# Fused adaLN, bidirectional HGRN2 and short-convolution layer: two weight loads move to ScalarE's queue, a head-weight request and the gate bounds move up, own affines move one job back

## The chip, the cores and the metric

The kernel runs on all eight NeuronCores of one Trainium2 chip, one program with different data on each core. The metric is the device time of the slowest core, in microseconds (us), as the median of several runs. The profile shows one execution; the rows are those of core 2, the slowest, where nothing else is said.

## The reference, cut to what matters

Each of four samples has 4096 latent tokens of width 1024 and a context of 256 tokens. The layer modulates a normalised input, projects it, runs two linear recurrences and a convolution side by side, and projects back:

```
shift, scale, gate = split(silu(c) @ w_ada + b_ada)        # and the same from c_ctx
h  = rmsnorm(x) * norm_w * (1 + scale) + shift              # 4096 x 1024
hc = rmsnorm(ctx) * norm_w * (1 + scale_c) + shift_c        # 256 x 1024
p  = h @ w_in;  pc = hc @ w_in[:, :HG_COLS]
f  = lb + (1 - lb) * sigmoid(z)      # lb: softmax over two logits, for each direction
k  = 1 - f;  S_t = diag(f_t) S_{t-1} + k_t v_t^T            # forward and backward, 8 heads of 128
y  = concat(rmsnorm(q . S) * onorm_w * silu(g), conv branch) @ w_out
out = rmsnorm(x + gate * y, final_norm_w)
```

The factor 1 - lb is a sigmoid of a difference of logits. It is called the gate bound here: the kernel holds it as `oml`, and its negative as `noml`.

## The kernel before, in words

A core works on one half of one sample. Its own 2048 tokens are in four blocks of 512 (`x_own`). Of the other 2048 tokens (`x_pre`, four blocks) and of the context it only needs the recurrent state that they leave. So there are two stages.

**Stage P** (functions `stageP_sp`, `stageP_pe`, `stageP_act`, `stageP_dve`, `stageP_pool`, one for each engine, synchronised by hand with semaphores) computes those states. It does three things side by side.

First, the modulation. `w_ss` holds shift and scale weights in eight pieces of 1 MB, one per 128 columns. Pieces 0, 2 and 4 go through TensorE (`ada`, L292), pieces 1, 3, 5, 6 and 7 through VectorE as products with an accumulator (`product`, L424). `columns` (L413, L414) and `products_done` (L430, L431) turn the sums into `modsb` and `gvec`, the bias and scale of the affine. VectorE waits for the small tensors `badafm` and `normw` (semaphore `d_misc`) before its first product. ScalarE needs `cv` to form `sc2`, which TensorE's `ada` reads.

Second, the preparation of nine blocks, in the order pre 3, 2, 1, 0, context, own 3, 2, 1, 0 (numbered p = 0 to 8). For each of its eight 128-row groups j: ScalarE squares (L342), TensorE sums the squares (L280), ScalarE forms the reciprocal root once for a block (`rstds`, L349 and L351), VectorE multiplies (`mult`, L408), and ScalarE applies scale and bias and writes bf16 (`affine`, L364).

Third, 48 jobs (n = 0 to 47). A job takes one head and one prepared block: gate projection `p_z` (L317), for most jobs also the value projection `p_v` (L327), a sigmoid on ScalarE (`s_sgp`, L389), f on GpSimd (L528), a scan and the key product on VectorE (L456, L459, L447), a turn of the keys on TensorE (L257) with its copy (`s_kts`, L439), and the outer product (L270). The first 24 jobs run block by block, the last 24 in threes: the last pre block (512 wide), then both directions of the context (256 wide). In job n VectorE and TensorE also do late parts of jobs n - 1 to n - 3. Weights are loaded for each head (`w_pa`, wait `d_pa{h}` in the first eight jobs; of head 0 the value half has a semaphore of its own, `d_pv0`).

The order of the work is written out by hand. `sq_jobs` says in which job the squares of a block are done, `ma_jobs` in which job the multiplications and the affines are done. In a job of ScalarE the order is sigmoid, squares, copy of the values (L397), affines, `rstds`. In a job of VectorE it is copy, scan, keys, `mult`, and sometimes a product for the context's modulation.

Loads are asked for on two queues. SyncE (SP, L212 to L246) asks for the conditioning row, the four quarters of block 0, `cv`, piece 0, `badafm` and `normw`, pieces 1 to 7 (piece 7 in two halves), `lbl` (the logits of the gate bounds), `onw` and `convw`. It then waits for `d_pa2` before it asks for block 1, and for `d_pa5` before block 2 and the later ones, each of which also waits for the affines of the block whose buffer it takes. GpSimd (L514 to L518, L538 to L539) asks for `w_pa`, with a cast to bf16 on the way: the gate half of head 0 when piece 4 has landed, the value half and heads 1 to 3 when the first half of piece 7 has, and heads 4 to 7 one by one ahead of f in jobs 0 to 3. ScalarE asks for nothing.

The gate bounds are formed last in the setup: VectorE takes the difference of logits (L482) after the products of piece 7, ScalarE the sigmoid (L378) after the affines of block 0, VectorE the negative (L484). Job 0's sigmoid and f wait for them.

**Stage C** then works on the own tokens (L703 and L710 are its projections); the change touches nothing in it. Its first matmul needs stage P's jobs to be nearly done.

The waits that start the requests for `w_pa`, and the place of the affines in a job:

```
e.wait_ge(S["d_ss7"], 16)        # L516: first half of piece 7, then d_pv0 and heads 1 to 3
for p, j in at_job(ma_jobs, n):  # ScalarE, L398; VectorE has the same list for mult
    affine(p, j)
```

Of the kernel before, what the change touches and what calls it, by code (L numbers as in the profile page):

```python
# [8 lines left out]
AF = mybir.ActivationFunctionType  # L9
ALU = mybir.AluOpType  # L10
# [16 lines left out]
def build(cfg):  # L27
    D, NH, NCC, KD, NM = cfg.D, cfg.NH, cfg.NCC, cfg.KD, cfg.NM
# [13 lines left out]
    wss_d = dt("w_ss", [KD, 128, 2 * D])  # L42
# [16 lines left out]
    with ExitStack() as es:  # L59
# [70 lines left out]
        ma_jobs = {1: [6, 6, 6, 6, 6, 6, 7, 7], 2: [12, 12, 13, 13, 14, 14, 15, 15], 3: [16, 16, 17, 17, 18, 18, 19, 19], 4: [20, 20, 21, 21, 22, 22, 23, 23],  # L130
                   5: [25, 25, 26, 27, 28, 28, 29, 30], 6: [32, 33, 34, 34, 35, 36, 37, 37], 7: [39, 40, 41, 42, 43, 43, 44, 45]}
        cx_order = [6, 7, 1, 3, 5]
        cx_jobs = [1, 2, 3, 4, 8, 9, 10, 11, 13, 14]

        def at_job(jobs_of, n):
            return [(p, j) for p in jobs_of for j in range(KD) if jobs_of[p][j] == n]
# [74 lines left out]
        def stageP_sp(e):  # L211
# [16 lines left out]
            def load_ss(j):  # L228
                if j < KD - 1:
                    e.dma_start(out=piece[j].rearrange("p a k c -> p (a k c)"), in_=wss_d[j, :, :]).then_inc(S[f"d_ss{j}"], 16)  # L230
                else:
                    e.dma_start(out=piece[j][:, 0].rearrange("p k c -> p (k c)"), in_=wss_d[j, :, 0:D]).then_inc(S[f"d_ss{j}"], 16)
                    e.dma_start(out=piece[j][:, 1].rearrange("p k c -> p (k c)"), in_=wss_d[j, :, D:2 * D]).then_inc(S[f"d_ss{j + 1}"], 16)
            load_x(0)
            e.dma_start(out=cv[:].rearrange("p a b -> p (a b)"), in_=cvec_d[:, :]).then_inc(S["d_c"], 16)
            for j in range(KD):
                load_ss(j)
                if j == 0:
                    e.dma_start(out=badafm[:], in_=badafm_d[:, :]).then_inc(S["d_misc"], 16)
                    e.dma_start(out=normw[:], in_=normw_d[:, :]).then_inc(S["d_misc"], 16)  # L240
            e.dma_start(out=lbl[:].rearrange("p a b c -> p (a b c)"), in_=lbl_d[:, :]).then_inc(S["d_lbl"], 16)
            e.dma_start(out=onw[:], in_=onw_d[:, :]).then_inc(S["d_misc2"], 16)
# [92 lines left out]
        def stageP_act(e):  # L335
# [17 lines left out]
            def affine(p, j):  # L353
# [7 lines left out]
                if p == 0:  # L361
# [3 lines left out]
                             scale=gvec[:, j, which:which + 1], bias=modsb[:, j, which:which + 1]).then_inc(S["a_ev"], 1)  # L365

            e.wait_ge(S["p_cb"], 1)
            for i in range(4):
# [3 lines left out]
            for j in range(KD):  # L372
                squares(0, j)
            rstds(0)
            for j in range(KD):
                affine(0, j)
            e.wait_ge(S["v_lb"], 1)
            e.activation(out=oml[:], in_=lbd[:], func=AF.Sigmoid, scale=-1.0).then_inc(S["a_lb"], 1)  # L378
            e.wait_ge(S["v_lb"], 2)
            e.wait_ge(S["g_ones"], 5)  # L380
            for n in range(NJ):
# [10 lines left out]
                if own:  # L392
# [4 lines left out]
                    e.activation(out=vt[i % 3][:, 0:N // 128, :], in_=pb[2][:, 0:N].rearrange("p (a b) -> p a b", b=128), func=AF.Copy).then_inc(S["a_vt"], 1)  # L397
                for p, j in at_job(ma_jobs, n):  # L398
                    affine(p, j)
# [4 lines left out]
        def stageP_dve(e):  # L404
# [57 lines left out]
            e.scalar_tensor_tensor(out=nb[:], in0=badafm[:, KD:2 * KD], scalar=1.0, in1=normw[:], op0=ALU.add, op1=ALU.mult).then_inc(S["v_nb"], 1)  # L462
            e.wait_ge(S["v_nb"], 1)
            for j in (1, None, 3, 5, 6, 7):
                if j is None:
                    for i in range(KD):
                        mult(0, i)
                    columns(0)
                    products_done(1, 0)
                    continue  # L470
                product(j, 0, 0)
                product(j, 1, 0)
                if j == 3:
                    columns(2)
                    products_done(3, 0)
                if j == 6:
                    columns(4)
                    products_done(5, 0)
                    products_done(6, 0)
            products_done(7, 0)  # L480
            e.wait_ge(S["d_lbl"], 16)
            e.tensor_tensor(out=lbd[:], in0=lbl[:, :, 0, :], in1=lbl[:, :, 1, :], op=ALU.subtract).then_inc(S["v_lb"], 1)  # L482
            e.wait_ge(S["a_lb"], 1)
            e.tensor_scalar(out=noml[:], in0=oml[:], scalar1=-1.0, scalar2=None, op0=ALU.mult).then_inc(S["v_lb"], 1)  # L484
            e.wait_ge(S["g_ones"], 5)
# [24 lines left out]
        def stageP_pool(e):  # L510
# [4 lines left out]
            e.dma_start(out=wpa[:, 0, 0].rearrange("p b c -> p (b c)"), in_=wpa_d[0, :, 0:KD * 128], max_dma_last_dim=4096).then_inc(S["d_pa0"], 16)  # L515
            e.wait_ge(S["d_ss7"], 16)  # L516
            e.dma_start(out=wpa[:, 0, 1].rearrange("p b c -> p (b c)"), in_=wpa_d[0, :, KD * 128:2 * KD * 128], max_dma_last_dim=4096).then_inc(S["d_pv0"], 16)
            for h in range(1, 4):  # L518
                load_pa(h)
# [1062 lines left out]
```

## Time and profile before

| | before |
|---|---|
| time, median of 3 runs | 929.39 us (929.07 to 929.49) |
| the profiled execution | 930.98 us |
| its span on core 2, from the first to the last instruction | 929.9 us |
| spans of the eight cores | 929.6, 923.3, 929.9, 923.7, 926.6, 923.0, 924.6, 927.7 us |
| TensorE busy | 873.3 us (94%) |
| VectorE, ScalarE, GpSimd busy | 668.9, 543.4, 376.9 us |
| bytes moved by DMA on core 2 | 87.99 MB |

The span is what the profile accounts for; 1.08 us of the profiled execution lie around it. That execution was 1.6 us above the median of the unprofiled runs, so differences are worked out inside the span and then taken off the median. Stage P ends near 244 us on core 2.

### The profile page before, as it was taken

The page shows a single profiled execution, that of the slowest core. Times are in us where ns is not written, and L with a number is a line of the kernel's source. Part 1 is how long each engine was busy: PE and PEld are TensorE (multiplying, and loading weights), DVE is VectorE, ACT ScalarE, POOL GpSimd, SP SyncE. Part 2 cuts the span into 40 slices and gives each one's busy share as a digit, 9 for nine tenths or more (in the row PEclk, how much of TensorE's full clock was granted, in tenths as well). Part 3 has the DMA queues.
Part 4 walks back from the last instruction along what each step waited for, and adds up shares of the span by engine and source line. Part 5 has one row for each costly group of instructions (what it writes and reads, how often), then busy time and mean ns, then how long its engine had stood idle before and what let it go on. Part 6 is the DMA issues. An engine that isn't in the chain of part 4 may idle for free.

```text
span 929.9 us, 21848 instructions; the slowest of 8 cores (923.0 to 929.9 us)
## 1 busy us (share of the span) xinstructions
PE 873.3 (94%) x6439; PEld 512.8 (55%) x6548; DVE 668.9 (72%) x1274; ACT 543.4 (58%) x918; POOL 376.9 (41%) x563
## 2 busy tenths in 40 slices
PE   6887999878989999999999999999999999999996
PEld 3764667665645555555555555555555555544443
DVE  0765888777796888888777777777777777655534
ACT  4326688876676566666656666666666656422222
POOL 1121333222334355355455455455455445343442
PEclk9999999999999999999999999999999999999998
DMA  8798569531311143143153143143143334435342
GB/s 250 227 174 205 156 146 202 121 92 48 137 41 68 23 75 53 24 74 53 24 75 53 24 75 53 24 74 53 24 75 53 69 63 78 129 98 163 137 159 113
DMA packets 62997, 87.99 MB, mean 95 GB/s; under 512 B 37537, under 2 KB 37537, under 8 KB 61857
## 3 DMA queue, kind: packets, MB, share of 16 engines
q1 hardware_dynamic: 48066, 57.22, 21.2%
q0 software_dynamic: 14816, 29.36, 19.2%
q8 instruction: 57, 0.93, 0.4%
q14 instruction: 58, 0.48, 0.2%
HBM read 99.15 MB, written 8.39 MB: 116 GB/s over the span
## 4 chain that ended last, share of the span: by engine, by line
PE 65%; DMA 7%; ACT 7%; issue 7%; DVE 6%; POOL 6%; SPq 1%; DVEq 0%; ACTq 0%; POOLq 0%
PE pb L703 45%; PE pb L710 6%; PE pb L327 4%; DMA s_wpa<-w_pa 4%; PE pb L317 4%; DMA s_wzb<-w_ss 3%; POOL s_wh L1401 3%; ACT s_hT_own L988 2%; PE pb L744 1%; POOL s_hT_own L1401 1%; DVE s_Ep L456 1%; POOL s_fp L528 1%; PE pb L280 1%; DVE s_xt L408 1%; DVE s_wh L1227 1%
## 5 line engine op out<-in xcount | busy, mean ns | idle before, releaser
L703 PE MATMUL pb<-s_hT_own,s_wh 128*128 128x512 bf16 x994 | 234.8, 379 | 4.5 <-DVE s_u L1199 1.8
L703 PE MATMUL pb<-s_hT_own,s_wc 128*128 128x512 bf16 x1017 | 235.6, 379 | 2.0
L703 PEld LDWEIGHTS pb<-s_hT_own,s_wc 128*128 128x128 bf16 x1024 | 98.4, 98 | 110.1 <-issue 2.0
L703 PEld LDWEIGHTS pb<-s_hT_own,s_wh 128*128 128x128 bf16 x1024 | 97.4, 98 | 110.2 <-issue 4.3
L1347 POOL TENSOR_TENSOR s_ymixT<-s_acc,s_cgt 128x512 bf16<-128x512 f32 x32 | 40.7, 1273 | 209.0 <-DVE s_acc L1170 209.0
L528 POOL TENSOR_SCALAR s_fp<-s_sgp,s_noml 128x512 f32<-128x512 f32 (+1 forms) x48 | 42.2, 880 | 141.2 <-ACT s_sgp L389 131.3
L937 ACT ACTIVATE s_sg<-pb 128x512 f32<-128x512 f32 x64 | 38.2, 597 | 88.3 <-PE pb L703 88.3
L924 ACT ACT_TABLE_LOAD x32 | 41.1, 1283 | 67.8 <-PE pb L703 67.7
L317 PE MATMUL pb<-s_hTp,s_wpa 128*128 128x512 bf16 x230 | 62.7, 396 | 9.7 <-ACT s_hTp L364 3.5
L1067 DVE SCALAR_TENSOR_TENSOR s_UG<-s_UG,s_rG,pb 128x128 f32<-128x128 f32 x120 | 41.6, 346 | 40.1 <-POOL s_SpG L1335 27.1
L1053 DVE SCALAR_TENSOR_TENSOR s_UF<-s_UF,s_rF,pb 128x128 f32<-128x128 f32 x120 | 41.7, 347 | 38.3 <-POOL s_SpF L1322 21.2
L1356 POOL TENSOR_SCALAR s_sg<-s_sg,s_nhoml,s_homl 128x512 f32<-128x512 f32 x64 | 54.9, 859 | 32.5 <-ACT s_sg L937 29.0
L327 PEld LDWEIGHTS pb<-s_wpa,s_hTp 128*128 128x128 bf16 x1024 | 61.0, 99 | 11.4 <-issue 4.9
L327 PE MATMUL pb<-s_wpa,s_hTp 128*128 128x128 bf16 x1024 | 63.7, 221 | 3.5 <-DMA s_wpa<-w_pa 2.2
L710 PE MATMUL pb<-s_wh,s_hT_own 128*128 128x128 bf16 x1024 | 62.4, 219 | 0.0
L782 PE MATMUL pb<-s_hT_own,s_ymixT 128*128 128x512 bf16 x250 | 60.5, 379 | 0.3
L710 PEld LDWEIGHTS pb<-s_wh,s_hT_own 128*128 128x128 bf16 x1024 | 58.6, 98 | 0.7
L1395 POOL TENSOR_SCALAR s_acc<-s_u,s_convw 128x512 f32<-128x512 f32 x32 | 36.2, 1133 | 52.6 <-DVE s_u L1199 52.6
L1112 DVE TENSOR_TENSOR_SCAN s_BB<-s_scanmask,s_BB 128x260 f32<-128x260 bf16 x64 | 51.1, 798 | 0.0
L1111 DVE TENSOR_TENSOR_SCAN s_BB<-s_scanmask,s_BB 128x260 f32<-128x260 bf16 x64 | 47.4, 741 | 3.5 <-ACT s_BB L945 3.5
L1322 POOL TENSOR_SCALAR s_SpF<-s_UF,s_rF 128x128 bf16<-128x128 f32 x120 | 47.9, 413 | 3.7 <-DVE s_UF L1053 2.9
L913 ACT ACTIVATE s_EP<-s_BB 128x512 f32<-128x512 f32 x64 | 40.2, 627 | 11.2 <-DVE s_BB L1112 10.6
(185 smaller groups left out, 1679.7 us busy)
## 6 DMA issues: line engine op xcount, KB each, us to landing
s_wh<-w_hd POOLq DMA_DIRECT2D x8, 1280.0 KB, 9.9
s_xt<-x_pre SPq DMA_DIRECT2D x16, 512.0 KB, 10.5
s_wc<-w_cv POOLq DMA_DIRECT2D x8, 1024.0 KB, 8.7
s_xt<-x_own SPq DMA_DIRECT2D x16, 512.0 KB, 4.3
s_hT_own<-x_res SPq DMA_DIRECT2D x11, 512.0 KB, 3.7
out<-s_wc SPq DMA_DIRECT2D x10, 512.0 KB, 2.8
s_ymixT<-w_ga SPq DMA_DIRECT2D x8, 512.0 KB, 6.1
s_wpa<-w_pa POOLq DMA_DIRECT2D x7, 512.0 KB, 21.0
```

Source lines behind the costliest of these rows:

```text
L317: mm = e.matmul(pb[n % 2][:, 0:N], lhsT=wpa[:, h, 0, j, :] if d == 0 else wzb[:, h, j, :], rhs=hT[:, j, 0:N], start=(j == 0), stop=(j == K ...
L327: mm = e.matmul(pb[2][:, i * 128:(i + 1) * 128], lhsT=hT[:, j, i * 128:(i + 1) * 128], rhs=wpa[:, h, 1, j, :], start=(j == 0), stop=(j == ...
L528: e.tensor_scalar(out=fp[n % 2][:, f0:f0 + N], in0=sgp[n % 2][:, 0:N], scalar1=noml[:, d, h:h + 1], scalar2=1.0, op0=ALU.mult, op1=ALU.add ...
L703: mm = e.matmul(bank[:, :], lhsT=w[:, j, :], rhs=hT_own[:, b, j, :], start=(j == 0), stop=(j == KD - 1))
L710: mm = e.matmul(bank[:, x * 128:(x + 1) * 128], lhsT=hT_own[:, b, j, x * 128:(x + 1) * 128], rhs=w[:, 4, j, :], start=(j == 0), stop=(j == ...
L782: mm = e.matmul(bank[:, :], lhsT=ymixT[:, mi, i * 128:(i + 1) * 128], rhs=wo4[mi // 4][:, mi % 4, hf * HALF:(hf + 1) * HALF], start=(k == ...
L1053: e.scalar_tensor_tensor(out=UF[:, v % 4, :], in0=cur, scalar=rF[n % 2][:, c % 4:c % 4 + 1], in1=PPF[:, (c % 4) * 128:(c % 4 + 1) * 128], ...
L1067: e.scalar_tensor_tensor(out=UG[:, v % 4, :], in0=cur, scalar=rG[hd % 2][:, c:c + 1], in1=PPG[:, (c % 4) * 128:(c % 4 + 1) * 128], op0=ALU ...
L1111: e.tensor_tensor_scan(out=X0, data0=scanmask[:, :], data1=X0, initial=0.0, op0=ALU.mult, op1=ALU.subtract).then_inc(S["v_sc2"], 1)
L1112: e.tensor_tensor_scan(out=X1, data0=scanmask[:, :], data1=X1, initial=0.0, op0=ALU.mult, op1=ALU.add).then_inc(S["v_sc2"], 1)
L1322: e.tensor_scalar(out=SpF[:, c, :], in0=cur, scalar1=rF[n % 2][:, c % 4:c % 4 + 1], scalar2=0.0, op0=ALU.mult, op1=ALU.add).then_inc(S["g_ ...
L1356: e.tensor_scalar(out=sg[:, k, :], in0=sg[:, k, :], scalar1=nhoml[:, d, hd:hd + 1], scalar2=homl[:, d, hd:hd + 1], op0=ALU.mult, op1=ALU.a ...
```

## The change

The diff does five things. Pieces 0 and 1 of `w_ss` are asked for by ScalarE as its first instructions, not by SyncE. `lbl` is asked for right behind block 0, ahead of `cv`; `badafm` and `normw` now stand behind piece 2. GpSimd asks for the value half of head 0 at piece 5 and for heads 1 to 3 at piece 6. The difference of logits, the sigmoid and the negative are formed early: ahead of the products, ahead of the affines of block 0, and ahead of the product of piece 5. The affines of blocks p = 5, 6 and 7 (own 3, 2, 1) run one job later than their multiplications.

```diff
+        af_jobs = {p: [n + (p >= 5) for n in ma_jobs[p]] for p in ma_jobs}
...
             def load_ss(j):
-                if j < KD - 1:
+                if 2 <= j < KD - 1:
...
-                else:
+                elif j == KD - 1:
...
             load_x(0)
+            e.dma_start(out=lbl[:].rearrange("p a b c -> p (a b c)"), in_=lbl_d[:, :]).then_inc(S["d_lbl"], 16)
             e.dma_start(out=cv[:].rearrange("p a b -> p (a b)"), in_=cvec_d[:, :]).then_inc(S["d_c"], 16)
-            for j in range(KD):
+            for j in range(2, KD):
                 load_ss(j)
-                if j == 0:
+                if j == 2:
                     e.dma_start(out=badafm[:], in_=badafm_d[:, :]).then_inc(S["d_misc"], 16)
                     e.dma_start(out=normw[:], in_=normw_d[:, :]).then_inc(S["d_misc"], 16)
-            e.dma_start(out=lbl[:].rearrange("p a b c -> p (a b c)"), in_=lbl_d[:, :]).then_inc(S["d_lbl"], 16)
...
+            for j in range(2):
+                e.dma_start(out=piece[j].rearrange("p a k c -> p (a k c)"), in_=wss_d[j, :, :]).then_inc(S[f"d_ss{j}"], 16)
             e.wait_ge(S["p_cb"], 1)
...
             rstds(0)
+            e.wait_ge(S["v_lb"], 1)
+            e.activation(out=oml[:], in_=lbd[:], func=AF.Sigmoid, scale=-1.0).then_inc(S["a_lb"], 1)
             for j in range(KD):
                 affine(0, j)
-            e.wait_ge(S["v_lb"], 1)
-            e.activation(out=oml[:], in_=lbd[:], func=AF.Sigmoid, scale=-1.0).then_inc(S["a_lb"], 1)
...
-                for p, j in at_job(ma_jobs, n):
+                for p, j in at_job(af_jobs, n):
                     affine(p, j)
...
             e.wait_ge(S["v_nb"], 1)
+            e.wait_ge(S["d_lbl"], 16)
+            e.tensor_tensor(out=lbd[:], in0=lbl[:, :, 0, :], in1=lbl[:, :, 1, :], op=ALU.subtract).then_inc(S["v_lb"], 1)
...
+                if j == 5:
+                    e.wait_ge(S["a_lb"], 1)
+                    e.tensor_scalar(out=noml[:], in0=oml[:], scalar1=-1.0, scalar2=None, op0=ALU.mult).then_inc(S["v_lb"], 1)
...
             products_done(7, 0)
-            e.wait_ge(S["d_lbl"], 16)
-            e.tensor_tensor(out=lbd[:], in0=lbl[:, :, 0, :], in1=lbl[:, :, 1, :], op=ALU.subtract).then_inc(S["v_lb"], 1)
-            e.wait_ge(S["a_lb"], 1)
-            e.tensor_scalar(out=noml[:], in0=oml[:], scalar1=-1.0, scalar2=None, op0=ALU.mult).then_inc(S["v_lb"], 1)
...
-            e.wait_ge(S["d_ss7"], 16)
+            e.wait_ge(S["d_ss5"], 16)
             e.dma_start(out=wpa[:, 0, 1].rearrange("p b c -> p (b c)"), in_=wpa_d[0, :, KD * 128:2 * KD * 128], max_dma_last_dim=4096).then_inc(S["d_pv0"], 16)
+            e.wait_ge(S["d_ss6"], 16)
             for h in range(1, 4):
                 load_pa(h)
```

## Rows read from the trace of the kernel before

**Rows 1.** Chain of waits that ended last, core 2: start us, us, what.
```profile
41.69 10.19 DMA s_wpa<-w_pa
...
55.56 23.84 DMA s_wpa<-w_pa
```
**Rows 2.** Windows, core 2: the last three columns are TensorE's clock, DMA share, GB/s.
```profile
3.00:7.00 4.00, 3.99 (x5) 1.78 (x6) 0.00 (x0) 0.00 (x0) 0.42 (x5) 1.00 0.96 133
39.00:40.00 1.00, 0.16 (x1) 0.07 (x1) 0.90 (x3) 0.00 (x0) 0.00 (x0) 1.00 0.56 128
40.00:43.00 3.00, 1.99 (x5) 0.72 (x6) 2.90 (x11) 1.86 (x3) 1.84 (x3) 1.00 0.04 13
43.00:44.00 1.00, 0.88 (x2) 0.10 (x1) 1.00 (x2) 0.36 (x1) 1.00 (x3) 1.00 0.16 12
46.00:60.00 14.00, 10.77 (x117) 8.57 (x118) 6.81 (x11) 4.04 (x7) 3.72 (x7) 1.00 1.05 145
60.00:84.00 24.00, 18.44 (x190) 12.79 (x191) 12.29 (x19) 11.20 (x19) 4.04 (x8) 0.93 1.01 228
```
**Rows 3.** Timeline of GpSimd, core 2: start, us, instruction [idle before, releaser].
```profile
31.38 0.73 POOL L515 DMA_DIRECT2D s_wpa<-w_pa  x1 [27.95 <-DMA s_hT_own<-w_ss]
41.16 0.53 POOL L517 DMA_DIRECT2D s_wpa<-w_pa  x1 [9.05 <-DMA s_wzb<-w_ss]
41.69 2.87 POOL L512 DMA_DIRECT2D s_wpa<-w_pa  x4
```
**Rows 4.** DMA issues at 2.82, 10.57, 31.38, 41.16: last column, us to landing.
```profile
s_xt<-x_pre SPq DMA_DIRECT2D x1, 512.0 KB, 10.7
...
s_wzb<-w_ss SPq DMA_DIRECT2D x1, 1024.0 KB, 27.4
...
s_wpa<-w_pa POOLq DMA_DIRECT2D x1, 256.0 KB, 8.9
...
s_wpa<-w_pa POOLq DMA_DIRECT2D x1, 256.0 KB, 7.2
```
**Rows 5.** Timeline of the setup, core 2: TensorE, VectorE, ScalarE.
```profile
32.19 6.97 PE L292 MATMUL pb<-s_sc,s_hT_own 128*128 128x2 f32 x32
...
42.83 1.23 DVE L424 SCALAR_TENSOR_TENSOR s_gate_bc<-s_wzb,s_Sst 128x1024 bf16<-128x1024 f32 x1
...
45.55 1.28 ACT L378 ACT_TABLE_LOAD   x1
...
47.55 0.60 ACT L389 ACTIVATE s_sgp<-pb 128x512 f32<-128x512 f32 x1 [0.48 <-DVE s_noml L484]
```
**Rows 6.** Timeline of TensorE, core 2: start of job 7 and of stage C.
```profile
85.52 1.67 PE L317 MATMUL pb<-s_hTp,s_wpa 128*128 128x512 bf16 x7 [0.79 <-ACT s_sgp L389]
...
243.76 1.67 PE L703 MATMUL pb<-s_hT_own,s_wh 128*128 128x512 bf16 x7 [0.39 <-ACT s_sgp L389]
```
**Rows 7.** The same two on core 3, which ends at 923.7 us.
```profile
79.90 1.45 PE L317 MATMUL pb<-s_hTp,s_wpa 128*128 128x512 bf16 x6 [1.66 <-DMA s_wpa<-w_pa]
...
237.43 1.89 PE L703 MATMUL pb<-s_hT_own,s_wh 128*128 128x512 bf16 x8 [0.17 <-ACT s_sgp L389]
```
**Rows 8.** Windows of core 3, columns as in rows 2.
```profile
3.00:7.00 4.00, 3.93 (x5) 1.82 (x6) 0.00 (x0) 0.00 (x0) 0.42 (x5) 1.00 1.02 271
37.00:41.00 4.00, 1.40 (x4) 0.65 (x5) 3.90 (x11) 1.38 (x2) 1.56 (x3) 0.50 0.47 89
41.00:43.00 2.00, 1.74 (x5) 0.25 (x2) 1.79 (x7) 0.84 (x2) 1.83 (x3) 0.50 0.91 124
```
**Rows 9.** Who waited for whom, core 2, 165 to 245: total us, times, longest.
```profile
ACT s_hT_own L364 <- DVE s_xt L408: 13.0, 11, 1.7
...
PE pb L270 <- DVE s_kts L439: 5.8, 7, 1.7
...
PE pb L280 <- ACT s_sqx L342: 3.8, 6, 1.0
```
**Rows 10.** Timeline of ScalarE, core 2: one affine of an own block.
```profile
190.03 0.81 ACT L364 ACTIVATE s_hT_own<-s_xt,s_modsb,s_gvec 128x512 bf16<-128x512 f32 x1 [0.57 <-DVE s_xt L408]
```

## The prediction

> **What bounds the kernel now.** I read four views in this order. The spans of the cores come first: cores 0 and 2 end at 929.6 and 929.9 us, cores 1, 3 and 5 at 923.0 to 923.7, so the metric is what the late cores do. The starts of job 7 and of stage C say where they fall behind. On core 2 these are at 85.52 and 243.76 us [rows 6], on core 3 at 79.90 and 237.43 [rows 7]. So 5.6 us of lag are there by job 7, 6.3 at stage C and 6.2 at the end. A microsecond won or lost before job 7 reaches the end nearly whole. This is the best evidence that the first 85 us matter, and nothing behind them gives the time back.
>
> The chain of waits then says what those 85 us wait for: loads of the head weights, `w_pa`. One piece of it runs from 41.69 for 10.19 us (head 1, landed at 51.88), another from 55.56 for 23.84 (head 6, landed at 79.40) [rows 1]. The reader should ask whether a load is late because it was asked for late, or because the DMA engines are full, and the windows answer it. From 46 to 84 us the DMA share is 1.05 and 1.01: full. Between 39 and 44 it is 0.56, then 0.04 for three microseconds, then 0.16 [rows 2]. That is a hole of 0.44 + 2.88 + 0.84 = 4.16 us of idle DMA in front of 40 us in which DMA is the bound. GpSimd's timeline gives its cause: it waits 9.05 us for the first half of piece 7, and only at 41.16 and 41.69 does it ask for the value half of head 0 and for heads 1 to 4 [rows 3]. By then what was asked for before has arrived: the gate half of head 0, asked for at 31.38, took 8.9 us, to 40.3 [rows 3, 4].
>
> **The requests for head weights.** Now the value half waits for piece 5 and heads 1 to 3 for piece 6. Piece 6 is asked for at 10.57 and lands 27.4 us later, at 37.97 [rows 4]. Piece 4 had landed at 31.38, where GpSimd's first wait ends [rows 3], so a piece takes 3.3 us and piece 5 lands near 34.7. So the burst that starts at 41.69 starts near 38.5, 3.2 us sooner, and the value half sooner still. The DMA needs some microseconds from a request to its first packets. The request of 41.16 leaves the share at 0.16 until 44 [rows 2, 3], 2.8 us. So head 1 can flow from about 41.3, and the value half, asked for near 35, flows right behind the gate half from 40.3 until then. The hole closes nearly whole, and since the engines are full from there to 84 us, every later load of stage P moves by its size: heads 1 to 7, and the blocks of `x` that wait for heads 2 and 5. I take 4.1 us. The lower bound is what core 3 has to close, 4 x 0.53 + 2 x 0.09 = 2.3 us [rows 8]. The upper bound is 4.6, if the start-up behind 44 us goes too. The requests for heads 5 to 7, one behind each job's f, don't bind: head 6 is asked for at 55.56 and needs 23.84 us behind the ones ahead of it [rows 1]. The price is that the value half and head 1 now share the engines with pieces 6 and 7. By bytes that is 256 KB at the 7.2 us of its own row at the most, with 2 us the likelier; products of piece 7 then end later.
>
> **The first two pieces on ScalarE's queue.** ScalarE has nothing to do in the first 10 us, so two issues cost it nothing. The amount of data ahead of piece 5 is the same as before. In the first microseconds the engines are already full, at a share of 0.96 and only 133 GB/s [rows 2], so I don't count on more bytes. What changes is the order: block 0 now shares with pieces 0 and 1, and with it `cv`, behind it in the queue. Its last quarter landed at 2.82 + 10.7 = 13.5 us [rows 4]. If both pieces came wholly first, it would land two pieces later, 6.6 us by the 3.3 above. Then the squares, their sums and the three `ada` slide by as much at the most: the last `ada` ends at 39.16 now [rows 5] and would by 45.8. Behind it stand, on VectorE, 0.5 us of columns and two products of 1.23 us [rows 5], then an affine of 0.81 [rows 10] and a matmul, so that job 0's sigmoid comes near 50.5 in place of 47.55. That is covered. The jobs behind it wait for loads: TensorE is busy 10.77 of 14 us and 18.44 of 24 between 46 and 84 [rows 2], 8.8 us of idle time, of which a shift of 4.1 leaves 4.7. Without that cover the 3 us would count. `badafm` and `normw` stand behind one piece as before, but in a shared stream; if they come near 24 us, VectorE starts its products 3 us later and has caught up when piece 6 lands. I cost all this at nothing, with a bound of 3 us of loss, and of 1.5 us of gain if the early stream runs faster.
>
> A rule of the Trainium skill speaks to it. "DMA: Bandwidth & Descriptors", in Queues, rings and completion order, says that each DMA engine goes round its queues packet by packet, and that the queues of SyncE and ScalarE run on the same 16 engines. By that rule the new queue takes bandwidth from block 0 and adds none, which would give most of the delay above and leave the sum as it stands.
>
> **The gate bounds.** The table load at 45.55 (1.28 us) and the sigmoid behind it, with the wait for the negative, stand between job 0's matmuls and its sigmoid at 47.55 [rows 5]. Both go into idle time of ScalarE ahead of the first affine. That is up to 1.3 us on job 0, and nothing at the end, because job 1 started at 52.01 when head 1 had landed and later jobs wait for loads again. `lbl` is 16 KB ahead of `cv`: nothing.
>
> **Own affines one job later.** ScalarE stood 13.0 us in 11 waits for VectorE's multiplication [rows 9]. Those waits go. But TensorE doesn't sit behind most of them: it waited 3.8 us for squares and 5.8 us for the copy of the keys [rows 9], and the second is VectorE's own lateness. Against that, the second affine of a 512 wide job now stands in a 256 wide one, which has less time: 0.81 us [rows 10] more ahead of the next sigmoid, in up to six groups of three jobs. Bounds: 5 us of gain, 4 us of loss. The nearest rows are the six waits for squares, of 0.6 us each, of which some lie behind a late affine. Near the middle, I take 0.5 us of gain.
>
> **The sum.** Inside core 2's span of 929.9 us: 4.1 + 0 + 0 + 0.5 = 4.6 us less, so 925.3. The profiled execution, 930.98, would be 926.4. The median is 1.6 us below that execution, so 929.4 - 4.6 = 924.8 us.
>
> **The rivals.** The early stream gets faster as well. Core 3 moved 271 GB/s between 3 and 7 us against 133 on core 2 [rows 2, 8], and it alone is 6 us ahead at job 7. A second queue with packets ready may lift the late cores halfway there, 2.5 us: 922.3. Against it: the share is at 0.96 already.
>
> The hole closes by half. If the value half and head 1 slow pieces 6 and 7, and the packets need their 2.8 us anew, about 2 us are won: 927.4.
>
> The hole doesn't close. While VectorE runs products with two inputs in SBUF, GpSimd may not get its descriptors written; on core 2 the products of piece 7 end at 44.06 [rows 5], just when the transfers begin. Now pieces 5 to 7 would hold the requests until nearly the same moment, and 0 to 1 us is left: 929.0. "SBUF — State Buffer" of the Trainium skill, in the warning on the "DVE blocks DMA" trap, describes such a lock for VectorE's two-port modes. Against it: core 3 has a DMA share of 0.91 from 41 to 43 while VectorE is busy 1.79 of 2 us [rows 8].
>
> Slower: eight cores now ask for 4 MB at once in place of 2 at a low rate. If the late cores lose by this as much as sets them apart from core 3 today, 6.3 us at stage C [rows 6, 7], against 4.6 won, the end is 931.1. The point from which it decides is a loss of more than 4.6 us by the landing of piece 6. For it: 133 GB/s at a full share shows engines that wait for memory. Against it: the bytes ahead of piece 6 are nearly the same.
>
> **How the numbers follow.** Forecast 0.62; faster early stream 0.12; half closed 0.13; not closed 0.08; slower 0.05. About 0.2%, 1.9 us, is what a measurement of this kernel can tell from no change. The first three cases are faster but for a tail of the half-closed one (0.02), so faster 0.85, same 0.10, slower 0.05. The range takes in the forecast with its bounds (a hole of 2.3 to 4.6, affines from a loss of 1 to a gain of 2) and most of the half-closed and the faster stream: 921.8 to 928.0.
>
> **What would show it.** Right: on core 2 the DMA share stays above 0.8 from 39 to 46; head 1 lands near 48, head 6 near 75.3; job 7 starts near 81.4 and stage C near 239.2; the sigmoid's table load is gone from 45.55; no wait of an own affine for the multiplication. Block 0 lands at 15 to 20 us. Wrong: a hole that remains, an `ada` that ends beyond 46 with job 1 behind 55, a job 7 that moves while stage C doesn't, or a landing of piece 6 that moves from 37.97 by more than 2 us.

## The result, and the profile after

| | before | after |
|---|---|---|
| median | 929.44 us | 927.16 us (926.2 to 927.55) |
| ratio, with its 95% interval | | 0.9971 (0.996 to 0.9981) |
| span of core 2 | 929.9 us | 925.1 us |
| spans of cores 0 to 7 | 923.0 to 929.9 us | 920.8, 921.6, 925.1, 924.9, 923.9, 922.4, 923.8, 922.1 us |
| stage C starts, over the cores | 236.35 to 243.76 us | 234.45 to 237.79 us |

The changed kernel is faster by 2.7 us by the ratio (1.8 to 3.7), 2.3 us by the medians. I forecast 4.6. The time lies inside the range of 921.8 to 928.0. One of the eight runs of each kernel was in a slower state (1019.32 us before, 1009.73 after); here and below such runs count in the medians and not in the ratios. The profiled execution, 926.20 us, is among the quickest of the changed kernel's runs, and the one before was slower than its median, so the 4.8 us between the two spans of core 2 overstate the gain.

Three numbers are followed through the rest, for each core. When does job 0's sigmoid start (the setup is done), when does job 6's (the loads or the jobs have set the pace), and when does stage C? From the start of stage C to the end it is 685.8 to 687.5 us on every core of every kernel below, so what differs at the start of stage C comes out at the end. Which cores are the late ones changes from one execution to the next, so ranges over the eight cores say more than one core does.

The windows of core 2 come first, to be set against [rows 2] (length, busy us of PE, PEld, DVE, ACT and POOL with their counts, granted clock, DMA share, GB/s):

```profile
3.00:7.00 4.00, 3.87 (x5) 1.82 (x6) 0.00 (x0) 0.00 (x0) 0.42 (x5) 1.00 1.10 304
39.00:40.00 1.00, 1.00 (x7) 1.00 (x6) 1.00 (x3) 0.92 (x2) 1.00 (x3) 1.00 0.92 182
40.00:43.00 3.00, 3.00 (x16) 3.00 (x16) 2.88 (x7) 0.60 (x1) 0.45 (x1) 1.00 1.09 201
43.00:44.00 1.00, 1.00 (x6) 1.00 (x7) 0.90 (x3) 0.00 (x0) 0.00 (x0) 1.00 1.25 178
46.00:60.00 14.00, 12.27 (x86) 7.46 (x85) 7.48 (x14) 5.43 (x8) 2.95 (x5) 1.00 1.04 201
60.00:84.00 24.00, 23.71 (x276) 17.24 (x275) 18.39 (x30) 15.57 (x25) 7.85 (x11) 1.00 0.80 178
```

The share between 39 and 44 us was 0.56, 0.04 and 0.16, and is now 0.92, 1.09 and 1.25: the hole is closed. So it is on all eight cores: from 39 to 44 us their share was 0.17 to 0.85 before and is 0.98 to 1.11 now. The last two lines tell the second half of the story. TensorE stood idle for 8.8 of these 38 us before. Now it stands idle for 1.73 + 0.29 = 2.0, and the DMA share from 60 to 84 us is down from 1.01 to 0.80. The bound has changed sides: from 60 us on it is TensorE that is full.

GpSimd's timeline shows the requests that did it, against [rows 3] (start, length, and in brackets the wait and what ended it):

```profile
30.29 0.74 POOL L519 DMA_DIRECT2D s_wpa<-w_pa  x1 [26.86 <-DMA s_hT_own<-w_ss]
33.49 0.53 POOL L521 DMA_DIRECT2D s_wpa<-w_pa  x1 [2.47 <-DMA s_hT_own<-w_ss]
37.60 2.85 POOL L516 DMA_DIRECT2D s_wpa<-w_pa  x4 [3.57 <-DMA s_wzb<-w_ss]
```

The value half is asked for at 33.49 and the burst of heads at 37.60, where they were at 41.16 and 41.69. The DMA issues on core 2, against [rows 4] (KB, then us from issue to landing). In this order they are piece 0 (issued at about 1.1), the last quarter of block 0 (3.0), `cv` (4.16), piece 6 (15.5), head 1 (37.6) and head 6 (58.9):

```profile
s_wh<-w_ss ACTq DMA_DIRECT2D x1, 1024.0 KB, 5.7
...
s_xt<-x_pre SPq DMA_DIRECT2D x1, 512.0 KB, 16.4
...
s_cv<-cvec SPq DMA_DIRECT2D x1, 8.0 KB, 15.6
...
s_wzb<-w_ss SPq DMA_DIRECT2D x1, 1024.0 KB, 21.6
...
s_wpa<-w_pa POOLq DMA_DIRECT2D x1, 512.0 KB, 8.4
...
s_wpa<-w_pa POOLq DMA_DIRECT2D x1, 512.0 KB, 12.1
```

Head 1 lands at 46.0 and head 6 at 71.0, where I had written 48 and 75.3. The loads have run ahead of the jobs. But block 0 lands at 19.4 in place of 13.5 us, and `cv` at 19.8. The queues show how. These are the packets, MB and share of ScalarE's queue (q10) and SyncE's (q1) on core 2, first from 3 to 5 us, then from 7 to 13:

```profile
q10 hardware_dynamic: 87, 0.71, 99.9%
...
q10 hardware_dynamic: 101, 0.80, 57.6%
q1 hardware_dynamic: 105, 0.40, 32.1%
```

From 3 to 5 us SyncE's queue moves no packet, and block 0 stands in it. From 7 to 13 the two move as many packets each, but ScalarE's have twice the bytes. Piece 0 lands near 6.8 us (1.1 + 5.7), where nothing can use it yet.

What the late block does is in the chain of waits (start, us, what), cut here at core 2's first 57 us. Before, its first long load was the first half of piece 7:

```profile
11.11 29.49 DMA s_wzb<-w_ss
```

Now it is:

```profile
4.16 15.62 DMA s_cv<-cvec
...
20.74 4.22 PE pb L281 x8
24.97 20.29 PE pb L293 x96
...
46.36 1.15 DVE s_gate_bc L427 x2
...
47.61 1.25 DVE s_gate_bc L427 x2
...
49.49 0.82 ACT s_hTp L365
...
51.04 3.41 PE pb L328 x32
54.45 2.57 PE pb L318 x8
```

No load of `w_pa` stands in it any more [rows 1 had two, of 34 us together]. In place of piece 7 and of them comes one load: the small row `cv`, behind block 0 in SyncE's queue. Behind it stand the sums of squares, all 96 matmuls of `ada` without a gap, two products of VectorE, an affine and then jobs. The 20.29 us of `ada` are now in the chain: what lands late ahead of them makes job 0 late. The same in ScalarE's timeline (the table load of [rows 5] is in its idle time now, 18 us earlier; then the sigmoids of jobs 0 and 6):

```profile
27.68 1.28 ACT L379 ACT_TABLE_LOAD   x1
...
51.14 0.60 ACT L392 ACTIVATE s_sgp<-pb 128x512 f32<-128x512 f32 x1 [0.83 <-PE pb L318]
...
80.92 0.60 ACT L392 ACTIVATE s_sgp<-pb 128x512 f32<-128x512 f32 x1
```

and in TensorE's (job 0's value projection, job 7's first gate matmuls, stage C):

```profile
50.83 3.62 PE L328 MATMUL pb<-s_wpa,s_hTp 128*128 128x128 bf16 x32
...
80.66 1.67 PE L318 MATMUL pb<-s_hTp,s_wpa 128*128 128x512 bf16 x7
...
237.79 1.46 PE L708 MATMUL pb<-s_hT_own,s_wh 128*128 128x512 bf16 x6 [0.17 <-ACT s_sgp L392]
```

Job 0 is 3.6 us later than before, yet job 7 is 4.9 us sooner (80.66 against 85.52) and stage C 6.0 us sooner [rows 6]. From job 0's sigmoid to job 6's it was 37.3 us before and is 29.8 now. Over all eight cores of the changed kernel it is 28.6 to 29.8 us, and from job 1's to job 6's it is 23.8 us on every one of them, early or late: a pace, not a wait. On core 3, which had no lag to lose, stage C starts at 237.48, as before at 237.43 [rows 7].

Of the own affines, the waits from 165 to 245 us (us in total, times, longest us), against [rows 9]:

```profile
PE pb L271 <- DVE s_kts L442: 7.3, 7, 1.7
...
ACT s_hT_own L365 <- DVE s_xt L411: 0.4, 1, 0.4
...
PE pb L281 <- ACT s_sqx L343: 0.3, 1, 0.3
```

ScalarE's 13.0 us in 11 waits are 0.4 in one, and TensorE's 3.8 us for squares are 0.3. Its wait for the copied keys grew from 5.8 to 7.3.

### The profile page after: what moved, and what is told of

Its sections match the earlier page's. It is cut to its first block, busy times and chain, and to the rows that moved or that the text cites. A ratio compares the mean times of both kernels' runs of the same rounds, so it can differ in the third digit from the quotient of the medians.

```text
span 925.1 us, 21958 instructions; the slowest of 8 cores (920.8 to 925.1 us)
## 1 busy us (share of the span) xinstructions
PE 880.2 (95%) x6548; PEld 512.9 (55%) x6548; DVE 669.0 (72%) x1274; ACT 543.8 (59%) x918; POOL 380.6 (41%) x563
## 4 chain that ended last, share of the span: by engine, by line
PE 81%; DVE 6%; issue 4%; ACT 4%; DMA 3%; POOL 1%; SPq 0%; DVEq 0%; ACTq 0%; POOLq 0%
PE pb L708 43%; PE pb L787 11%; PE pb L715 6%; PE pb L328 5%; PE pb L318 5%; PE pb L293 2%; DMA s_cv<-cvec 2%; PE pb L749 1%; PE pb L281 1%; DVE s_xt L411 1%; DMA s_ktF<-s_kh 1%; DVE s_Ep L459 1%; PE pb L763 1%; PE pb L271 1%; PE pb L766 1%
## 5 line engine op out<-in xcount | busy, mean ns | idle before, releaser
L708 PE MATMUL pb<-s_hT_own,s_wh 128*128 128x512 bf16 x1024 | 241.1, 379 | 2.7 <-DVE s_u L1204 1.8
L533 POOL TENSOR_SCALAR s_fp<-s_sgp,s_noml 128x512 f32<-128x512 f32 (+1 forms) x48 | 44.8, 934 | 135.8 <-ACT s_sgp L392 126.4
L318 PE MATMUL pb<-s_hTp,s_wpa 128*128 128x512 bf16 x256 | 65.7, 396 | 3.9 <-ACT s_hTp L365 3.6
L1117 DVE TENSOR_TENSOR_SCAN s_BB<-s_scanmask,s_BB 128x260 f32<-128x260 bf16 x64 | 51.6, 806 | 0.0
```

Source lines behind the costliest of these rows:

```text
L318: mm = e.matmul(pb[n % 2][:, 0:N], lhsT=wpa[:, h, 0, j, :] if d == 0 else wzb[:, h, j, :], rhs=hT[:, j, 0:N], start=(j == 0), stop=(j == K ...
L533: e.tensor_scalar(out=fp[n % 2][:, f0:f0 + N], in0=sgp[n % 2][:, 0:N], scalar1=noml[:, d, h:h + 1], scalar2=1.0, op0=ALU.mult, op1=ALU.add ...
L708: mm = e.matmul(bank[:, :], lhsT=w[:, j, :], rhs=hT_own[:, b, j, :], start=(j == 0), stop=(j == KD - 1))
L1117: e.tensor_tensor_scan(out=X1, data0=scanmask[:, :], data1=X1, initial=0.0, op0=ALU.mult, op1=ALU.add).then_inc(S["v_sc2"], 1)
```

## The experiments

Two theories stood at the start. **One:** the sooner requests bring the gain, and ScalarE's queue gives part of it back, because it delays block 0 and so job 0. **Two:** the queue helps, by making the cores alike (stage C starts within 3.3 us over the cores after, within 7.4 before), and the requests bring less than the hole. The medians of the kernel before were 929.92 us beside the first four, 929.39 beside the next four and 929.38 beside the last four.

### One part at a time

The requests alone, put into the kernel before:

```diff
-            e.wait_ge(S["d_ss7"], 16)
+            e.wait_ge(S["d_ss5"], 16)
...
+            e.wait_ge(S["d_ss6"], 16)
             for h in range(1, 4):
```

> The kernel before with one part of the change: the value half of head 0 asked for at piece 5 and heads 1 to 3 at piece 6. Theory 1 (the closed DMA hole makes the whole gain, and the ScalarE queue only costs): DMA share above 0.8 from 39 to 46 us on every core, job 7 of the slowest core at 81 to 82 us, time 925 to 926.5 us. Theory 2 (the ScalarE queue helps, by evening out the early stream of the late cores): the hole closes, but the late cores keep part of their lag, job 7 at 83 or later, time 927.5 to 928.5.

Measured: 926.78 us, 0.9966 (0.9954 to 0.9978), 3.2 us faster. Core 3's windows, where [rows 8] has a part of the same stretch:

```profile
39.00:44.00 5.00, 2.70 (x7) 0.94 (x7) 3.36 (x12) 2.22 (x3) 0.72 (x2) 0.50 1.06 183
```

The slowest core's job 6 sigmoid starts at 79.78 us, where it was 84.83. On all eight cores the share is 0.97 to 1.10 there. This part alone brings as much as the whole change does.

The own affines alone:

```diff
+        af_jobs = {p: [n + (p >= 5) for n in ma_jobs[p]] for p in ma_jobs}
...
-                for p, j in at_job(ma_jobs, n):
+                for p, j in at_job(af_jobs, n):
                     affine(p, j)
```

> The kernel before with only the own affines one job later. Both theories: the waits of own affines for the multiplication (13.0 us in 11 on core 2) go, job 7 stays at 85.5 on the slowest core, and the time changes by 0.5 us down, between 1.5 down and 1 up.

Measured: 929.71 us, 0.9999 (0.9987 to 1.001). The waits are gone from its trace, and the time is the same.

ScalarE's queue alone (the last two lines stand ahead of everything else on ScalarE):

```diff
-            for j in range(KD):
+            for j in range(2, KD):
                 load_ss(j)
-                if j == 0:
+                if j == 2:
...
+            for j in range(2):
+                e.dma_start(out=piece[j].rearrange("p a k c -> p (a k c)"), in_=wss_d[j, :, :]).then_inc(S[f"d_ss{j}"], 16)
```

> The kernel before with only pieces 0 and 1 asked for by ScalarE (badafm and normw behind piece 2). Theory 1: block 0 and cv land near 20 us in place of 13.6, the last ada ends at 45 in place of 39, and since the DMA hole of 4 us in front of the head weights remains, job 7 stays within 1 us of 85.5 and the time within 1 us of before. Theory 2: the spread of the cores at the start of stage C falls from 7.4 us to under 4, and the time falls by 1.5 to 2.5 us.

Measured: 930.43 us, 1.0007 (0.9998 to 1.0017). The last `ada` ends at 42.0 to 46.2 us on its cores, and job 0's sigmoid starts at 49.1 to 53.3. Core 4, the slowest, in the window of the hole:

```profile
39.00:44.00 5.00, 5.00 (x25) 5.00 (x25) 4.27 (x8) 0.80 (x2) 3.19 (x5) 1.00 0.36 42
```

The share is 0.36: the queue does nothing to the hole. With the hole there, a job 0 that is 5.1 us later in the mean of the cores (51.6 against 46.5) costs little, because on the slowest cores the loads are later still. This is the cover that my prediction counted on, and it holds here. Stage C starts within 6.9 us over the cores (235.47 to 242.39), hardly less than the 7.4 of before. So the queue alone does not make the cores alike, and the time does not fall: theory two fails here. Nor does the closed hole alone: stage C starts within 5.1 us over the cores with the requests alone, and within 3.2 to 7.2 in the kernels below that have no queue. The cores are most alike where both are there (3.3 and 4.0 us in two traces), since all eight then go by job 0 and the same pace behind it.

The change without the queue (SyncE asks for pieces 0 and 1 again, `badafm` and `normw` behind piece 0):

```diff
-                if 2 <= j < KD - 1:
+                if j < KD - 1:
...
-            for j in range(2, KD):
+            for j in range(KD):
                 load_ss(j)
-                if j == 2:
+                if j == 0:
...
-            for j in range(2):
-                e.dma_start(out=piece[j].rearrange("p a k c -> p (a k c)"), in_=wss_d[j, :, :]).then_inc(S[f"d_ss{j}"], 16)
```

> The kernel after the change with pieces 0 and 1 asked for by SyncE again. Theory 1: cv lands near 13.7, the last ada ends near 39, job 0's sigmoid comes near 46 in place of 51, and the time is 1 to 2 us below that of the changed kernel, 925 to 926. Theory 2: the late cores lose the even stream, time 0.5 to 1.5 us above the changed kernel, 927.7 to 928.7.

Measured: 925.88 us, 0.9956 (0.9942 to 0.997), 4.1 us faster than before. The last `ada` ends at 37.2 to 39.7 us, job 0's sigmoid starts at 44.5 to 46.7. On core 4, ScalarE's sigmoids of jobs 0 and 6:

```profile
44.72 0.60 ACT L390 ACTIVATE s_sgp<-pb 128x512 f32<-128x512 f32 x1 [0.82 <-PE pb L318]
...
79.57 0.60 ACT L390 ACTIVATE s_sgp<-pb 128x512 f32<-128x512 f32 x1
```

These are 34.9 us apart where the changed kernel has 29: here the loads bind again, as TensorE's timeline of the same core says:

```profile
61.16 1.89 PE L318 MATMUL pb<-s_hTp,s_wpa 128*128 128x512 bf16 x8 [1.86 <-DMA s_wpa<-w_pa]
...
67.83 0.82 PE L281 MATMUL pb<-s_sqx,s_ones_b 128*128 128x512 bf16 x3 [2.55 <-DMA s_wpa<-w_pa]
68.48 3.58 PE L318 MATMUL pb<-s_hTp,s_wpa 128*128 128x512 bf16 x8
```

So there are two limits to job 6. In this kernel, where loads bind on most cores, its sigmoid starts at 75 to 80 us, and job 0 plus 29 us lets it start at 73 to 76 without the queue and at 77 to 81 with it. The later one counts. In the changed kernel it is the second.

### The changed kernel again, and the queue put behind block 0

The changed kernel was run once more beside the next three, with the same code.

> The changed kernel itself, beside the others of this call. Both theories: 926.5 to 927.5 us, job 0's sigmoid at 48 to 51.5 us on every core, and from there to job 6's sigmoid 29 us, TensorE's own pace.

Measured: 927.12 us, 0.9977 (0.9968 to 0.9986). Job 0's sigmoid starts at 48.0 to 52.2 us, job 6's 28.6 to 29.9 us behind that and 23.8 behind job 1's, on all eight cores again. The same kernel twice, at 0.9971 and 0.9977, against the two ratios without the queue, 0.9956 above and 0.9944 below: the queue costs 0.0015 to 0.0033, or 1.4 to 3.1 us. None of these four was measured beside another of the other kind, and some of the intervals overlap. Beside the second, 0.9977, ran the kernel with the requests and the affines alone, further below: 0.9946, which is 2.9 us less, with intervals that do not overlap. It lacks the queue and also the early gate bounds, but those bring nothing at the end, as shown below.

Next, ScalarE asks for pieces 0 and 1 only when block 0 has landed. That keeps the new queue and takes it out of block 0's way. The requests stand behind ScalarE's four SiLUs:

```diff
-            for j in range(2):
-                e.dma_start(out=piece[j].rearrange("p a k c -> p (a k c)"), in_=wss_d[j, :, :]).then_inc(S[f"d_ss{j}"], 16)
...
+            e.wait_ge(S["d_x3"], 16)
+            for j in range(2):
+                e.dma_start(out=piece[j].rearrange("p a k c -> p (a k c)"), in_=wss_d[j, :, :]).then_inc(S[f"d_ss{j}"], 16)
```

> The changed kernel, but ScalarE asks for pieces 0 and 1 only when block 0 has landed, behind its four SiLUs. Theory 1 (the ScalarE queue costs because its two pieces delay block 0 and cv, and with them the three ada and job 0): block 0 lands near 13.5, cv near 14, the last ada ends at 40 to 42, job 0's sigmoid at 46 to 48.5, time 925.7 to 926.6. Theory 3 (it costs by more packets in flight on two queues, whatever their order): still 927 to 927.5.

Measured: 931.1 us, 1.0016 (1.0006 to 1.0026). The expectation was 925.7 to 926.6, a miss of some 5 us. Its trace, on core 0: the issues first (the first line is three quarters of block 0, then pieces 0 and 1),

```profile
s_xt<-x_pre SPq DMA_DIRECT2D x3, 512.0 KB, 9.7
...
s_wh<-w_ss ACTq DMA_DIRECT2D x1, 1024.0 KB, 13.4
s_wc<-w_ss ACTq DMA_DIRECT2D x1, 1024.0 KB, 18.8
```

then TensorE (the first `ada`), VectorE (the first product) and ScalarE (job 0's and job 6's sigmoid):

```profile
26.93 13.79 PE L293 MATMUL pb<-s_sc,s_wh 128*128 128x2 f32 x64 [7.40 <-DMA s_wh<-w_ss]
```

```profile
32.75 1.23 DVE L428 SCALAR_TENSOR_TENSOR s_gate_bc<-s_wc,s_Sst 128x1024 bf16<-128x1024 f32 x1 [15.05 <-DMA s_wc<-w_ss]
```

```profile
54.71 0.60 ACT L393 ACTIVATE s_sgp<-pb 128x512 f32<-128x512 f32 x1 [0.83 <-PE pb L318]
...
83.65 0.60 ACT L393 ACTIVATE s_sgp<-pb 128x512 f32<-128x512 f32 x1
```

Block 0 landed near 13.4 us, as meant. But pieces 2 and later, which SyncE had asked for by then, shared the engines with pieces 0 and 1, and these landed at 26.8 and 32.7 us. I had expected them first, and they came among the rest: from 20 to 27 us ScalarE's queue moved 156 packets on this core and SyncE's 157. TensorE had nothing for 7.40 us, VectorE for 15.05, and job 0's sigmoid came at 53.1 to 55.2. Job 6's came 28.5 to 29.9 us later, with a DMA share of 0.71 to 1.22 over the cores between 40 and 43 us. The kernel refutes my expectation of it, and theory three's 927 to 927.5 did not come either. It supports what theory one says of job 0, in a stronger form: job 0's sigmoid comes at 54.1 us in the mean of the cores, where the two traces of the changed kernel have 49.7 and 50.9, so 3.2 to 4.4 us later, and the end is 4.0 us later. Where the jobs go by their own pace and not by loads, a microsecond of job 0 is a microsecond of time.

Where loads bind, block 2 of `x` could make room for the heads. In the kernel without the queue:

```diff
-            e.wait_ge(S["d_pa5"], 16)
+            e.wait_ge(S["d_pa7"], 16)
```

> The variant without the ScalarE queue, and block 2 asked for when the weights of head 7 have landed in place of head 5. Theory 1 (without the queue the loads of heads 6 and 7 bound jobs 6 and 7 again): heads 6 and 7 land 2 to 4 us sooner, job 6's sigmoid comes at 75 to 77 us in place of 78.5 on the slowest core, time 923.5 to 925. Rival (TensorE's pace is the bound by then, or block 2 comes too late for the squares of job 8): no change or up to 1 us slower, 925.9 to 927.

Measured: 924.9 us, 0.996 (0.9947 to 0.9973), the slowest core's job 6 at 78.32 us, where I had expected 75 to 77. The ratio is what the kernel without this edit gives (0.9956 and 0.9944). It brings nothing that these runs resolve.

### The requests with the affines, and the gate bounds

> The kernel before with the requests for head weights sooner and the own affines later, and nothing else. Against the variant with the requests alone (926.8) it shows the affines, against the variant without the ScalarE queue (925.9) the early gate bounds. Theory 1: affines 0.5 to 1.2 us down, gate bounds 0 to 0.5: 925.6 to 926.4. Rival (the affines do nothing in the time, as when they were moved alone): 926.6 to 927.2.

This is the kernel before with both edits of the first two experiments. Measured: 924.55 us, 0.9946 (0.9933 to 0.9959). The same again beside the last four:

> Requests sooner and own affines later, once more, beside the variant that also has the early gate bounds. If the gate bounds bring nothing or cost (lbl ahead of cv, lbd ahead of the products): 924.5 to 925.5 and not above the other. If they bring the 1.3 us that they take off job 0: above the other by 0.5 us or more.

Measured: 924.66 us, 0.995 (0.9938 to 0.9962). Against the requests alone, 0.9966, the affines bring 0.0016 to 0.0020, or 1.5 to 1.9 us; by themselves they had brought nothing. Both intervals overlap that of 0.9966, and the three were not measured side by side. The change without the queue has the affines as well, was measured beside the requests alone, and is only 0.0010 or 0.9 us below them. So a gain of some 1 to 2 us is likely and not certain. From job 8's sigmoid to stage C it is, in the mean of the cores, 150.35 us before and 148.45 with the affines alone; 149.9 with the requests alone, 147.5 and 148.7 with both. Over all traces of this study it is 149.8 to 150.4 in the three without the affines and 147.5 to 149.9 in the eleven with them, 150.0 and 148.8 in the mean. So the affines save about 1.2 us of stage P on average, but not in every trace.

The kernel without the queue was then run once more. It is the one above with the gate bounds formed early (and `lbl` ahead of `cv`):

> The change without the ScalarE queue, once more. Job 0's sigmoid comes 1 to 1.5 us sooner than in the variant without the early bounds (44.7 to 46.5 against 45.6 to 48); since loads bound jobs 5 to 7 there, the time is the same within 0.5 us, 924.5 to 925.9.

Measured: 924.8 us, 0.9944 (0.9931 to 0.9957). Against 924.66 it is no difference. Job 0's sigmoid starts at 43.2 to 46.8 us in place of 45.0 to 47.2, so the gate bounds are worth 1.2 us there in the mean of the cores, and nothing at the end, where loads bind.

### Two versions beyond the change

The first adds the later block 2 to requests and affines:

> Requests sooner, own affines later, and block 2 asked for behind head 7. If heads 6 and 7 wait for block 2's bytes: job 6's sigmoid on the slowest core at 77 to 78 in place of 79, time 0.5 to 1.5 us below the variant with block 2 at its old place. If TensorE's pace bounds by then: the same within 0.4 us.

Measured: 923.08 us, 0.9936 (0.9923 to 0.9949), some 1.5 us below its neighbour at 0.995, with overlapping intervals. Beside the 0.996 of the other kernel with this edit it settles nothing.

The second is requests and affines, with the value half of head 0 asked for right behind its gate half, at piece 4, and heads 1 to 3 one piece sooner as well:

```diff
-            e.wait_ge(S["d_ss7"], 16)
...
+            e.wait_ge(S["d_ss5"], 16)
             for h in range(1, 4):
```

> Requests sooner and own affines later, the value half asked for with piece 4 and heads 1 to 3 with piece 5. The hole is closed already, so the DMA has no idle time left to fill and heads only take bytes from pieces 6 and 7: piece 7 lands 2 to 4 us later, job 0's sigmoid at 49 to 51, time 0.5 to 2 us above the variant with pieces 5 and 6. Rival (sooner is always better while TensorE waits for heads 4 to 7): 0.5 to 1.5 us below it.

Measured: 922.94 us, 0.9933 (0.9919 to 0.9947), 6.2 us faster than before by the ratio and the fastest median of the study. I had expected it slower, since pieces 6 and 7 would share the engines. GpSimd's timeline on core 0:

```profile
30.66 0.74 POOL L516 DMA_DIRECT2D s_wpa<-w_pa  x1 [27.22 <-DMA s_hT_own<-w_ss]
31.39 0.54 POOL L517 DMA_DIRECT2D s_wpa<-w_pa  x1
33.14 2.86 POOL L513 DMA_DIRECT2D s_wpa<-w_pa  x4 [1.21 <-DMA s_hT_own<-w_ss]
```

The heads are asked for at 33.14, 4.5 us sooner than in the changed kernel, and job 0's sigmoid comes at 46.2 to 48.1 us, 0.8 later in the mean of the cores than in the kernel beside it, not at 49 to 51 as I had written. Job 6's comes at 75.0 to 78.1 in place of 74.4 to 79.5: sooner on the slowest core, and the same in the mean, 76.3. Its interval overlaps the one of 0.995, so that it is faster than its neighbour is not shown; that it is faster than the changed kernel (0.9971, 0.9977) is not in doubt.

## Why the prediction came out as it did

**The hole** was forecast at 4.1 us (2.3 to 4.6) and measured alone at 3.2 us (2.1 to 4.3). The mechanism is the one written down: the burst moved by 4.1 us (I had 3.2), the share stays near 1, and in these traces core 2 gains while core 3, which was early before, gains next to nothing. The rivals in which it closes by half or not at all are refuted by 0.92, 1.09 and 1.25 in place of 0.56, 0.04 and 0.16. The time of the first of them, 927.4, is nearer to the measured 927.16 than my 924.8, and that is chance: its mechanism did not happen. From 41 to 43 us GpSimd's own queue moved 184 packets on core 2 while VectorE was busy with two-input products (2.88 of 3 us from 40 to 43), and the share was 1.09 from 40 to 43: no lock of the descriptors is to be seen here.

**ScalarE's queue** is the step that failed: "I cost all this at nothing", with "That is covered" behind it. It costs 1.4 to 3.1 us, about the bound of 3 us that the prediction gave. The delay itself was foreseen to half a microsecond or so: block 0 at 19.4 (at the most 20.1), the last `ada` at 45.2 (45.8), job 0's sigmoid at 51.14 (50.5). The cover was counted wrong. I took TensorE's 8.8 us of idle time, took off 4.1 for the hole and called the 4.7 left free for both edits. But a job can't begin before the one ahead of it, and the work between the two sigmoids takes about 29 us on every core of the changed kernel. By that, job 6 comes at 51.1 + 29 = 80 us at the soonest, and the loads with the hole closed allow 79.8 or sooner (the slowest core with the requests alone). The rows said as much: from job 0's sigmoid at 47.55 to job 7 at 85.52 [rows 5, 6] are 38.0 us, and less 8.8 of idle time 29.2. Behind my own 50.5 for job 0 that gives job 7 at 79.7, so that only 1.7 us were to spare before the loads' 81.4, not 4.7. Both sides of this then came out against it. The loads ran ahead of the forecast (head 6 at 71.0, not 75.3), and job 0 came as late as 52.15 on one core of the second trace. The spare time was gone, and the slowest of eight cores sets the metric. Part of the 29 us is slow matmuls at the start: the 32 of job 0's value projection took 3.62 us, against 1.95 for the same 32 in the next job.

A rule of the Trainium skill bears on the delay, in "DMA: Bandwidth & Descriptors", Queues, rings and completion order: the engines serve queues in turn, packet by packet, and both hardware queues run on the same 16 engines. The traces agree in part: 101 packets of one queue and 105 of the other from 7 to 13 us, and 156 and 157 from 20 to 27 us in the kernel with the queue behind block 0. From 3 to 5 us, with 87 packets of ScalarE's queue and none of SyncE's, turns are not what the trace shows, and why stays open. Both together make block 0 land 5.9 us later.

**A faster early stream** did come about: 304 GB/s on core 2 from 3 to 7 us against 133 [rows 2], though 248 against 271 on core 3 [rows 8]. Nor was core 3 alone in its fast start before, as the prediction has it: cores 1, 5 and 6 moved 273 to 284 and end as early. The gain did not last. From 3 to 13 us the eight cores moved 241 to 301 GB/s before and 224 to 258 after. Piece 6 landed at 37.1 in place of 37.97 us. That rival's 922.3 was not reached, and the experiments without the queue are faster, not slower. The slower rival (4 MB asked for at once by eight cores) has nothing for it: it needed piece 6 to land more than 4.6 us later, and it landed 0.9 sooner.

**Own affines** were taken at 0.5 us, between 5 of gain and 4 of loss. With the requests sooner they measure some 1 to 2 us, with overlapping intervals, and alone nothing. So the term was likely too small, by up to 1.5 us. Why they bring nothing alone stays open: their waits are gone there too, and its profiled execution had late loads on several cores (stage C at up to 242.88 us), which may hide it.

**The gate bounds** are worth nothing at the end, as costed.

The change without the queue measures 0.9956 and 0.9944, 4.1 and 5.2 us, and the requests with the affines 0.9946 and 0.995, 5.0 and 4.6 us, beside the 4.6 forecast. That they meet it is in part luck: the hole was 0.9 too large and the affines too small by about as much. The queue takes 2.2 us of it back, by the means of the ratios with and without it, which leaves the 2.1 to 2.7 us of the two measurements of the changed kernel. The range held the result because it allowed for smaller gains than the forecast's.

## What to carry to other kernels

Idle time on an engine behind a late load can be spent once. When one edit brings the loads forward and another makes the first job later, work out the earliest time of a later job twice, from the loads and from the first job plus the engine's own work, on the slowest core, and take the later of the two. A request that only waits for bytes to drain belongs ahead of the drain. How far ahead is found by moving it; no run here went so far that the time rose. A second queue brings its own loads sooner, here piece 0 by some 10 us (near 6.8 us in place of 4.58 + 12.5 = 17.1 on core 2), and with full engines it takes that from the other queue, here from block 0, which the kernel needed first.

## What the runs showed of the hardware

A late load can cost TensorE twice. In the kernel without the queue, core 4's TensorE waited 2.55 us for a load until 67.83. In the windows behind it the granted clock is 0.62 and then 0.52, near the lower of its two levels (1.2 and 2.4 GHz):

```profile
66.00:67.00 1.00, 0.00 (x0) 0.00 (x0) 1.00 (x1) 0.58 (x2) 0.00 (x0) 1.00 1.09 266
...
68.00:70.00 2.00, 2.00 (x7) 0.75 (x6) 0.00 (x0) 0.00 (x0) 0.00 (x0) 0.62 1.08 170
70.00:72.00 2.00, 2.00 (x7) 0.72 (x6) 0.00 (x0) 0.00 (x0) 0.00 (x0) 0.52 0.97 168
```

There the gate projection took 3.58 us for what takes 1.89 us at 61.16. I had costed waits at their own length only. It does not happen each time: on core 0 of the kernel with the queue alone, TensorE waited 2.51 us until 71.64, and the gate projection behind it took 1.89.

In the changed kernel job 0's value projection took 3.3 to 3.6 us on all eight cores, in place of 1.95. On core 0 it runs from 47.97 to 51.59, and the granted clock there is the lower level:

```profile
48.00:51.00 3.00, 3.00 (x30) 3.00 (x29) 1.15 (x1) 0.60 (x1) 1.39 (x2) 0.50 1.09 163
51.00:53.00 2.00, 2.00 (x13) 1.13 (x12) 1.89 (x3) 0.60 (x1) 0.00 (x0) 0.84 1.12 172
```

On cores 2, 4 and 6 the record says 1.00 in that stretch, though the same 32 matmuls took as long (3.62, 3.52 and 3.62 us). So a record of 1.00 does not prove full speed, and the length of a known group is the better sign. A low clock is the likely cause on these cores too, which their records do not show.

The start-up of a request was also longer than its issue lets one think: in the kernel before, 2.8 us passed from the request at 41.16 to the first rise of the share [rows 2, 3]. And bytes from 3 to 7 us differ twofold between cores at a nearly full share. Before, cores 0, 2, 4 and 7 moved 133 to 155 GB/s and the other four 271 to 284; the first four are those that end late. With ScalarE's queue all eight moved 241 to 309, in three traces (the queue alone, and the changed kernel twice). The profile does not show the cause. That the low stream makes those cores late is not shown either: with the queue alone it is gone, and cores 0, 2, 4 and 7 still end latest, at 927.4 to 928.4 us.
